# A chunked state-space scan on one core: the weighting of X by time steps and the gating by z placed on Pool

## The chip, the core and the metric

The kernel runs on one core of a Trainium2 chip. A core has five engines with a queue of instructions each, in order: TensorE (PE in the profile; its weight loads are PEld), VectorE (DVE), ScalarE (ACT), GpSimd (POOL, called Pool here) and SyncE (SP, which here only issues DMAs). Engines wait for one another by semaphores alone. The metric is the time of one execution on the device in microseconds; the time of a kernel is the median of its runs.

## The reference, cut to what matters

The program is two transformer-like blocks over 1024 tokens of width 1024: a Mamba-2-like mixer with a Fourier branch, then attention and a mixture of experts. The part that matters here is the state-space mixer of the first block, over eight chunks of 128 tokens:

```
y_f = scan(xs, dt_f, ...)            # forward in time
y_b = flip(scan(flip(xs), dt_b, ...))  # backward in time
# inside a scan: xc = x * dt;  y_diag = (C B^T . L) xc;  y_off = C prev_state . exp(cum)
y = y_f + y_b + d_skip * xs
gated = y * silu(z)
out = gated * rsqrt(mean(gated^2)) * norm_w
```

`x * dt` (24 heads of 64 columns, one dt for each token and head, for either direction) and `y * silu(z)` are the two products that the change places on another engine.

## The kernel before, in words

`state_space` (L979) runs after the transforms of the stage before. It goes over 8 chunks `c` and in each over 4 groups `g` of 6 heads; `n = 4c + g` counts iterations 0 to 31. All loads, products and vector work are written out once, in the order of the loop at L1199, and each engine takes from that order its own instructions. What an iteration `n` holds, engine by engine:

- DVE: `gather(n-1)` (L1135) adds the finished product from PSUM to y; `vector_step(n-1)` steps the state (L1159 scales H, two tiles in SBUF; L1161 adds the product in PSUM); `weights(n+1)` (L1079) makes two weight tiles M from E and the masked pairs, all in SBUF; `differences(n+2)` (L1061) is six small instructions whose two tensors lie in SBUF. At g = 0 follows `gate(c-1)` (L1166), y times z, 128 by 1536. At g = 2 follow `norm(c-1)` (L1180, L1184), `timed(0, c+1)` (L1087), X times the forward dt, 128 by 1536, and `vector_pairs(c+1)` (L1050), which reads PSUM. At g = 3 follows `timed(1, c+1)`, the same for the backward dt.
- PE: `from_states(n)` (L1098, L1099), `within_chunk(n)` (24 small products of M with the timed X, L1122; it waits for M of n and for both `timed` of its chunk), `tensor_step(n)` (L1152), `both(n)` (L1127; it waits for `scale(n)` and ends what `gather(n)` waits for).
- ACT: `scale(n)` (L1110), `exponents(n+2)` (L1069, behind the differences), at g = 0 `roots(c-1)` (L1173, L1175; it waits for the gate's semaphore `z_used`) and at g = 2 the issue of `store(c-1)` (L1189), behind the norm. `scale(n+1)` stands behind `roots` in this queue.
- Pool: `skip_and_weigh(c+1)` alone, at g = 2 of each chunk from 1 on: L1142 (X times the decay, into `xd`; it waits for X of the chunk) and L1145 (X times the skip weight, into the y tile; it waits until the store of chunk c-1 has landed, as that tile is used again).
- SP: `load_sums(n+2)` (L1018, behind earlier differences), at g = 1 `load_chunk(c+1)` (L1025, L1030) and `load_z(c)` (L1035, which waits for `z_used`).

Tiles are double: chunk c uses buffer c % 2. Before the loop (L1197, L1198) the first two chunks' `skip_and_weigh` are on Pool, and on DVE two sets of differences, `timed(0,0)`, `timed(1,0)`, the pairs and the first M. The quoted lines are those that decide who waits:

```
pe.wait_ge(*M_done.at(n + 1))            # within_chunk, L1115
pe.wait_ge(*timed_done.at(2 * c + 2))    # L1116
act.wait_ge(*z_used.at(c + 1))           # roots, L1169
sp.wait_ge(*z_used.at(c))                # load_z, L1034
pool.wait_ge(*stored[b].at(c // 2))      # skip_and_weigh, L1144
```

Of the kernel before, what the change touches and what calls it, by code (L numbers as in the profile page):

```python
# [7 lines left out]
ALU, ACT, AX = mybir.AluOpType, mybir.ActivationFunctionType, mybir.AxisListType  # L8
# [4 lines left out]
DF, DS, NBC, NST = 512, 1536, 4, 128  # L13
NH, HP, HG = 24, 64, 6
# [97 lines left out]
def over(ap, axis, n):  # L112
    a = ap.unsqueeze(axis)
    shape = list(a.shape)
    shape[axis] = n
    return a.to_broadcast(shape)


def heads(ap):
    return ap.rearrange("p (h d) -> p h d", d=HP)  # L120
# [858 lines left out]
def state_space(core, dram, tables):  # L979

    pe, dve, act, pool, sp = core.pe, core.dve, core.act, core.pool, core.sp
    mats = tables["mats"]
    with Stage(core) as s:
        t = {k: s.sb("s_" + k, [P, NT + NC, 2 * NH]) for k in ("dt", "ec", "dec", "et")}
        t.update({k: s.sb("s_" + k, [P, NT, NH]) for k in ("gap", "back")})
        Xs = [s.sb(f"s_X{b}", [P, DS + NBC * NST]) for b in range(2)]
        xds = [s.sb(f"s_xd{b}", [P, DS]) for b in range(2)]
        H, HB = s.sb("s_H", [P, DS]), s.sb("s_HB", [P, NT, DS])
        with Stage(core) as before:
# [4 lines left out]
        xfs = [[s.sb(f"s_xf{b}{w}", [P, DS]) for w in range(2)] for b in range(2)]  # L994
        E = [s.sb(f"s_E{b}", [P, HG, P]) for b in range(2)]
        M = [[s.sb(f"s_M{b}{w}", [P, HG, P]) for w in range(2)] for b in range(2)]
        yts = [s.sb(f"s_y{b}", [P, DS]) for b in range(2)]
        y2 = [s.sb(f"s_y2{w}", [P, 384]) for w in range(2)]
        sq, skip, nw = s.sb("s_sq", [P, 384]), s.sb("s_skip", [P, NH]), s.sb("s_nw", [P, DS])
        zt = s.sb("s_z", [P, DS])  # L1000
        ss, sd, rs = (s.sb(f"s_{k}", [P, NBC]) for k in ("ss", "sd", "rs"))
        rows_in, xb_in, X_in, z_in, stored = s.dma("s_norm_rows_in"), s.pair("s_xb_in"), s.pair("s_X_in"), s.dma("s_z_in"), s.pair("s_mix_stored")
        sums_in = s.pair("s_sums_in")
        cb_summed, cb_done = s.sem("cb_summed"), s.sem("cb_done")
        diffed, E_done, M_done, timed_done, off_summed, scaled, summed, gathered = (s.sem("s_" + k) for k in (
            "diffed", "E_done", "M_done", "timed", "y_off_summed", "y_off_scaled", "y_summed", "y_gathered"))
        skipped, weighed, stepping, stepped = (s.sem("s_" + k) for k in ("skipped", "weighed", "H_summed", "H_stepped"))
        vec, z_used, squared, rooted, gated = (s.sem("s_" + k) for k in ("gate_vec", "z_used", "squared", "rooted", "gated"))
        MASK = (mats[:, C_LE, :], mats[:, C_GE, :])
        N = NBC * NT  # L1010
        col = lambda k, c, a, n=1: t[k][:, c, a:a + n]
# [25 lines left out]
        def tensor_pairs(c):  # L1037
            if c:
                pe.wait_ge(*cb_done.at(c))
            pe.wait_ge(*xb_in[c % 2].at(c // 2 + 1))  # L1040
            for g in range(NBC):
                last = pe.matmul(core.bank[:, 0, 128 * g:128 * g + 128], xb[c % 2][:, g, :], xb[c % 2][:, NBC + g, :], start=True, stop=True)
            last.then_inc(*cb_summed.up())

        def vector_pairs(c):
            dve.wait_ge(*cb_summed.at(c + 1))
            if c >= 2:
                dve.wait_ge(*M_done.at(4 * c - 4))
            for w in range(2):
                last = dve.tensor_tensor(cbs[c % 2][:, w, :, :], core.bank[:, 0, :].rearrange("p (g n) -> p g n", g=NBC),  # L1050
                                         over(MASK[w], 1, NBC), ALU.mult)
            last.then_inc(*cb_done.up())

        def differences(n):

            c, g = n // NBC, n % NBC
            dve.wait_ge(*sums_in[n % 2].at(n // 2 + 1))
            if n >= 2:
                dve.wait_ge(*M_done.at(n - 1))
            for h in range(HG):  # L1060
                last = dve.scalar_tensor_tensor(out=E[n % 2][:, h, :], in0=sums[n % 2][:, 0, h, :], scalar=col("gap", c, HG * g + h),  # L1061
                                                in1=sums[n % 2][:, 1, h, :], op0=ALU.subtract, op1=ALU.min)
            last.then_inc(*diffed.up())

        def exponents(n):
            c, g = n // NBC, n % NBC
            act.wait_ge(*diffed.at(n + 1))
            for h in range(HG):
                last = act.activation(E[n % 2][:, h, :], E[n % 2][:, h, :], ACT.Exp, bias=col("back", c, HG * g + h))  # L1069
            last.then_inc(*E_done.up())  # L1070

        def weights(n):
            c, g = n // NBC, n % NBC
            dve.wait_ge(*E_done.at(n + 1))
            dve.wait_ge(*cb_done.at(c + 1))
            if n >= 2:
                dve.wait_ge(*summed.at(n - 1))
            for w in range(2):
                last = dve.tensor_tensor(M[n % 2][w][:], E[n % 2][:], over(cbs[c % 2][:, w, g, :], 1, HG), ALU.mult)  # L1079
            last.then_inc(*M_done.up())  # L1080

        def timed(w, c):
            b = c % 2
            dve.wait_ge(*X_in[b].at(c // 2 + 1))
            if c >= 2:
                dve.wait_ge(*summed.at(4 * c - 4))
            dve.tensor_tensor(heads(xfs[b][w][:]), heads(Xs[b][:, 0:DS]), over(col("dt", c, NH * w, NH), 2, HP), ALU.mult).then_inc(*timed_done.up())  # L1087

        def from_states(n):

# [46 lines left out]
        def skip_and_weigh(c):  # L1137
            b = c % 2
            pool.wait_ge(*X_in[b].at(c // 2 + 1))
            if c >= 2:  # L1140
                pool.wait_ge(*stepping.at(4 * c - 4))
            pool.tensor_tensor(heads(xds[b][:]), heads(Xs[b][:, 0:DS]), over(col("dec", c, 0, NH), 2, HP), ALU.mult).then_inc(*weighed.up())  # L1142
            if c >= 2:
                pool.wait_ge(*stored[b].at(c // 2))  # L1144
            pool.tensor_tensor(heads(yts[b][:]), heads(Xs[b][:, 0:DS]), over(skip[:], 2, HP), ALU.mult).then_inc(*skipped.up())  # L1145
# [15 lines left out]
            dve.tensor_tensor(state, state, core.bank[:, 1, 0:384], ALU.add).then_inc(*stepped.up())  # L1161

        def gate(c):
            dve.wait_ge(*z_in.at(c + 1))
            dve.wait_ge(*gathered.at(4 * c + 4))
            dve.tensor_tensor(yts[c % 2][:], yts[c % 2][:], zt[:], ALU.mult).then_inc(*z_used.up())  # L1166

        def roots(c):
            act.wait_ge(*z_used.at(c + 1))  # L1169
# [24 lines left out]
        load_chunk(1), load_z(0)  # L1194
        pool.wait_ge(*rows_in.at(2))
        dve.wait_ge(*rows_in.at(2))
        tensor_pairs(0), skip_and_weigh(0), skip_and_weigh(1)  # L1197
        differences(0), exponents(0), differences(1), exponents(1), timed(0, 0), timed(1, 0), vector_pairs(0), weights(0)  # L1198
        for n in range(N + 1):  # L1199
            c, g = n // NBC, n % NBC  # L1200
            if n:
                gather(n - 1), vector_step(n - 1)
            if n < N:
                from_states(n), scale(n), within_chunk(n), tensor_step(n), both(n)
            if n + 1 < N:
                weights(n + 1)
            if n + 2 < N:
                load_sums(n + 2), differences(n + 2), exponents(n + 2)
            if g == 0 and c:
                gate(c - 1), roots(c - 1)  # L1210
            if g == 1 and c:
                if c + 1 < NT:
                    load_chunk(c + 1)
                if c < NT:
                    load_z(c)
            if g == 1 and c + 1 < NT:
                tensor_pairs(c + 1)
            if g == 2 and c:
                norm(c - 1), store(c - 1)
                if c + 1 < NT:  # L1220
                    skip_and_weigh(c + 1)
            if g >= 2 and c + 1 < NT:
                timed(g - 2, c + 1)
            if g == 2 and c + 1 < NT:
                vector_pairs(c + 1)
# [1586 lines left out]
def late(core, dram, tables):  # L2812

    pool, act, sp = core.pool, core.act, core.sp
    with Stage(core) as s:
# [17 lines left out]
        def bring_back():  # L2833
# [15 lines left out]
           "iqT": (NAH, 2 * HD, SEQ), "dkT": (2, HD, SEQ), "ikT": (2, HD, SEQ), "ofoxT": (512, SEQ), "odsaT": (512, SEQ), "x2": (SEQ, D), "h2": (SEQ, D),  # L2849
           "y": (SLOT_TILES * P, D)}  # L2850
STAGES = (project_first, state_space, attentions, late)


# [30 lines left out]
```

## Time and profile before

| | before |
|---|---|
| time, median of 3 runs (lowest to highest) | 3227.93 us (3226.97 to 3234.61) |
| the profiled execution: its span, first to last instruction | 3227.8 us |
| the scan (L1042 to L1189) in that span | 823 us to 1135 us |
| busy in the span: PE, DVE, ACT, POOL | 86%, 69%, 39%, 17% |

The span is the whole of the profiled execution's own time as far as the profile shows it, and 0.1 us below the median. Starts are microseconds from the span's start. A row of the time line gives start, length, engine, line, what is written from what, shapes and the count of merged instructions; in brackets stands the idle time of the engine ahead of it and what ended that. Rows of several instructions run from the first start to the last end, and a VectorE instruction's recorded length overlaps its successor's by about 0.08 us.

### The profile page before, as it was taken

How to read it: one execution, taken by the hardware profiler on the slowest of the kernel's cores; microseconds unless marked ns; L12 is line 12 of the kernel's file. 1: busy time of each engine (PE TensorE's matmuls, PEld its weight loads, DVE VectorE, ACT ScalarE, POOL GpSimd, SP SyncE). 2: the span in 40 equal slices, each digit the busy share in tenths (PEclk: the TensorE clock that was granted, in tenths of full speed). 3: DMA queues.
4: the chain of work that ended last, by engine and by line, in shares of the span. 5: the costliest groups of instructions: out<-in, count | busy, mean ns of one | idle time of the engine just before them, and what ended most of it. 6: DMA issues, size and time to landing. Idle time of an engine off the chain costs nothing.

```text
span 3227.8 us, 35683 instructions
## 1 busy us (share of the span) xinstructions
PE 2773.2 (86%) x13092; PEld 2222.7 (69%) x13092; DVE 2216.2 (69%) x2968; ACT 1273.7 (39%) x2076; POOL 560.4 (17%) x347
## 2 busy tenths in 40 slices
PE   6999999979588789699889958787798499999992
PEld 3777777755366568578767847676687478888882
DVE  5699965526688746744726979942643499999985
ACT  3222221110266621222224116564332277777772
POOL 1432310000111100001200035454220011111102
PEclk9999999989788889899999979999899599999996
DMA  6233347534355361234452274021535499999996
GB/s 215 98 116 113 108 171 241 189 131 143 135 202 181 115 247 57 80 107 120 110 128 69 76 155 93 21 50 50 209 118 184 189 376 412 417 413 414 412 374 229
DMA packets 257399, 586.34 MB, mean 182 GB/s; under 512 B 27525, under 2 KB 158581, under 8 KB 240962
## 3 DMA queue, kind: packets, MB, share of 16 engines
q1 hardware_dynamic: 184786, 453.20, 38.8%
q0 software_dynamic: 31392, 68.38, 7.2%
q10 hardware_dynamic: 41040, 62.40, 5.3%
q8 instruction: 108, 1.77, 0.2%
q14 instruction: 73, 0.60, 0.1%
HBM read 463.26 MB, written 120.65 MB: 181 GB/s over the span
## 4 chain that ended last, share of the span: by engine, by line


## 5 line engine op out<-in xcount | busy, mean ns | idle before, releaser
L2535 DVE TENSOR_TENSOR e_low<-e_raw,e_high 128x4096 fp32r<-128x4096 f32 x99 | 437.9, 4424 | 69.9 <-ACT e_high L2529 69.8
L2529 ACT ACTIVATE e_high<-e_raw 128x4096 fp32r<-128x4096 f32 x99 | 359.6, 3634 | 31.3 <-DVE weight L2486 24.9
L134 PE MATMUL banks<-h_high,w 128*128 128x512 f32 (+1 forms) x1088 | 308.5, 367 | 9.1 <-POOL w L362 4.4
L134 PE MATMUL banks<-p_w_high,p_high 128*128 128x512 f32 (+1 forms) x640 | 250.1, 391 | 14.7 <-DVE p_w_low L1591 14.7
L134 PE MATMUL banks<-p_w_low,p_high 128*128 128x512 f32 (+1 forms) x640 | 245.9, 384 | 0.0
L134 PE MATMUL banks<-p_w_high,p_low 128*128 128x512 f32 (+1 forms) x640 | 245.6, 384 | 0.0
L134 PEld LDWEIGHTS banks<-h_high,w 128*128 128x128 f32 x1088 | 195.1, 190 | 48.5 <-POOL w L362 4.8
L134 PE MATMUL banks<-e_high,e_xhigh 128*128 128x512 f32 x528 | 211.4, 400 | 9.6 <-issue 7.2
L493 DVE SCALAR_TENSOR_TENSOR acc<-img,taps,acc 128x1024 f32<-128x1024 f32 x160 | 209.8, 1311 | 5.7
L134 PE MATMUL banks<-e_high,e_xlow 128*128 128x512 f32 x528 | 207.8, 394 | 0.0
L134 PE MATMUL banks<-e_low,e_xhigh 128*128 128x512 f32 x528 | 207.4, 393 | 0.0
L134 PE MATMUL banks<-h_low,w 128*128 128x512 f32 (+1 forms) x544 | 198.2, 364 | 0.0
L2666 POOL DMA_INDIRECT e_x<-h,ids x33 | 87.2, 2641 | 494.6 <-PE banks L144 459.1
L1490 DVE TENSOR_SCALAR_CACHE_REDUCE c_rows<-c_rows,i_cand 128x384 bf16<-128x384 f32 (+5 forms) x186 | 168.9, 943 | 2.4 <-DVE i_cand L1502 0.3
L2069 POOL TENSOR_TENSOR a_P<-a_P,a_rc 128x2048 f32<-128x2048 f32 (+7 forms) x64 | 134.9, 2110 | 112.2 <-DVE a_rc L2061 111.5
L134 PEld LDWEIGHTS banks<-p_w_high,p_high 128*128 128x128 f32 x640 | 123.5, 193 | 37.2 <-issue 15.1
L1122 PE MATMUL banks<-s_xf,s_M 128*128 128x64 f32 x768 | 107.3, 306 | 48.5 <-DVE s_M L1079 25.8
L1122 PEld LDWEIGHTS banks<-s_xf,s_M 128*128 128x128 f32 x768 | 107.2, 222 | 60.1 <-DVE s_M L1079 26.9
L134 PEld LDWEIGHTS banks<-p_w_high,p_low 128*128 128x128 f32 x640 | 123.1, 192 | 23.9
L134 PEld LDWEIGHTS banks<-p_w_low,p_high 128*128 128x128 f32 x640 | 123.5, 193 | 21.8
L1069 ACT ACTIVATE s_E<-s_E,s_back 128x128 f32<-128x128 f32 x192 | 59.5, 390 | 158.5 <-DVE s_E L1061 158.5
L134 PEld LDWEIGHTS banks<-e_high,e_xhigh 128*128 128x128 f32 x528 | 100.8, 191 | 30.4 <-issue 10.5
(496 smaller groups left out, 6468.5 us busy)
## 6 DMA issues: line engine op xcount, KB each, us to landing
e_raw<-in_exp_w SPq DMA_DIRECT2D x99, 2048.0 KB, 10.6
s_sums<-cumT SPq DMA_DIRECT2D x32, 768.0 KB, 4.3
w_raw<-in_w_in SPq DMA_DIRECT2D x20, 1024.0 KB, 6.5
s_X<-xtok SPq DMA_DIRECT2D x19, 1024.0 KB, 7.6
p_raw<-in_w_in SPq DMA_DIRECT2D x18, 1024.0 KB, 6.7
y<-e_y ACTq DMA_DIRECT2D x33, 512.0 KB, 10.9
xbcT<-res ACTq DMA_DIRECT2D x20, 640.0 KB, 2.9
xtok<-xt ACTq DMA_DIRECT2D x20, 640.0 KB, 4.1
```

What stands on the lines that cost most here:

```text
L134: last = pe.matmul(out, a, b, start=start and n == 0, stop=stop and n == len(pairs) - 1)
L493: dve.scalar_tensor_tensor(out=grid, in0=src, scalar=wt, in1=grid, op0=ALU.mult, op1=ALU.add).then_inc(*tapped.up())
L1069: last = act.activation(E[n % 2][:, h, :], E[n % 2][:, h, :], ACT.Exp, bias=col("back", c, HG * g + h))
L1122: pe.matmul(core.bank[:, y0, HP * h:HP * h + HP], M[n % 2][w][:, h, :], xfs[c % 2][w][:, c0:c0 + HP], start=h == 0 and w == 0, stop=False)
L1490: dve.tensor_scalar(self.junk[n][:, 0:P * (j + 1)], self.score[j], threshold, 0.0, op, ALU.add, accum_out=count).then_inc(*self.found.up())
L2069: pool.tensor_tensor(both, both, over(rc[b][:], 2, L), ALU.mult).then_inc(*scaled.up())
L2529: act.activation(self.high[p % HIGHS][:], self.raw[p % RAWS][:], ACT.Copy).then_inc(*self.high_done.up())
L2535: dve.tensor_tensor(self.low[p % HIGHS][:], self.raw[p % RAWS][:], self.high[p % HIGHS][:].bitcast(F32), ALU.subtract).then_inc(*self.low_ ...
L2666: pool.indirect_dma_start(out=x[b][:], out_offset=None, in_=dram["h2"], in_offset=bass.IndirectOffsetOnAxis(ap=ids[:, m:m + 1].bitcast(U32 ...
```

## The change

The two `timed` products of a chunk and its `gate` are issued on Pool in place of DVE, with their waits. In Pool's queue a chunk's order is then: `gate(c-1)` at g = 0; L1142, L1145 and `timed(0, c+1)` at g = 2; `timed(1, c+1)` at g = 3. Ahead of the loop both `timed` of chunk 0 come first on Pool, then the two `skip_and_weigh`; those of chunk 1 follow at once, with the wait for X of chunk 1 alone. No other engine's instructions or order change, and no DMA is moved.

```diff
         def timed(w, c):
             b = c % 2
-            dve.wait_ge(*X_in[b].at(c // 2 + 1))
+            pool.wait_ge(*X_in[b].at(c // 2 + 1))
             if c >= 2:
-                dve.wait_ge(*summed.at(4 * c - 4))
-            dve.tensor_tensor(heads(xfs[b][w][:]), heads(Xs[b][:, 0:DS]), over(col("dt", c, NH * w, NH), 2, HP), ALU.mult).then_inc(*timed_done.up())
+                pool.wait_ge(*summed.at(4 * c - 4))
+            pool.tensor_tensor(heads(xfs[b][w][:]), heads(Xs[b][:, 0:DS]), over(col("dt", c, NH * w, NH), 2, HP), ALU.mult).then_inc(*timed_done.up())
...
         def gate(c):
-            dve.wait_ge(*z_in.at(c + 1))
-            dve.wait_ge(*gathered.at(4 * c + 4))
-            dve.tensor_tensor(yts[c % 2][:], yts[c % 2][:], zt[:], ALU.mult).then_inc(*z_used.up())
+            pool.wait_ge(*z_in.at(c + 1))
+            pool.wait_ge(*gathered.at(4 * c + 4))
+            pool.tensor_tensor(yts[c % 2][:], yts[c % 2][:], zt[:], ALU.mult).then_inc(*z_used.up())
...
-        tensor_pairs(0), skip_and_weigh(0), skip_and_weigh(1)
-        differences(0), exponents(0), differences(1), exponents(1), timed(0, 0), timed(1, 0), vector_pairs(0), weights(0)
+        tensor_pairs(0)
+        differences(0), exponents(0), differences(1), exponents(1), timed(0, 0), timed(1, 0), skip_and_weigh(0), skip_and_weigh(1), vector_pairs(0), weights(0)
```

## Rows read from the trace of the kernel before

**Rows 1.** The page's first part: busy time, share of the span, instructions of each engine
```profile
PE 2773.2 (86%) x13092; PEld 2222.7 (69%) x13092; DVE 2216.2 (69%) x2968; ACT 1273.7 (39%) x2076; POOL 560.4 (17%) x347
```

**Rows 2.** Stretches: length, busy time of each engine, granted clock, DMA; scan, one chunk
```profile
823.00:1135.00 312.00, 233.71 (x1152) 179.21 (x1152) 250.68 (x432) 180.19 (x663) 45.14 (x17) 0.81 0.46 165
...
942.50:976.50 34.00, 29.32 (x145) 22.57 (x145) 30.36 (x55) 22.72 (x83) 5.52 (x2) 0.85 0.51 186
```

**Rows 3.** Groups of the scan, DVE and POOL: busy us, mean ns; idle before, releaser
```profile
L1087 DVE TENSOR_TENSOR s_xf<-s_X,s_dt 128x1536 f32<-128x1536 f32 x16 | 27.9, 1747 | 0.0
...
L1166 DVE TENSOR_TENSOR s_y<-s_y,s_z 128x1536 f32<-128x1536 f32 x8 | 14.0, 1748 | 0.0
...
L1145 POOL TENSOR_TENSOR s_y<-s_X,s_skip 128x1536 f32<-128x1536 f32 x8 | 22.9, 2868 | 99.6 <-DMA mix<-s_y 99.6
L1142 POOL TENSOR_TENSOR s_xd<-s_X,s_dec 128x1536 f32<-128x1536 f32 x8 | 22.1, 2765 | 267.3 <-DMA s_nw<-in_ssd_norm_w 160.6 <-DMA s_X<-xtok 106.6
```

**Rows 4.** Time line of one chunk, norm to norm: DVE, ACT, Pool and PE
```profile
944.83 1.75 DVE L1087 TENSOR_TENSOR s_xf<-s_X,s_dt 128x1536 f32<-128x1536 f32 x1
944.94 0.33 ACTq L1189 DMA_DIRECT2D mix<-s_y  x1
...
946.50 1.28 DVE L1050 TENSOR_TENSOR s_cb<-banks,mats 128x512 f32<-128x512 f32 x2
947.70 0.54 DVE L1135 TENSOR_TENSOR s_y<-s_y,banks 128x384 f32<-128x384 f32 x1
...
948.69 2.76 POOL L1145 TENSOR_TENSOR s_y<-s_X,s_skip 128x1536 f32<-128x1536 f32 x1 [16.51 <-DMA mix<-s_y]
948.74 0.55 DVE L1161 TENSOR_TENSOR s_H<-s_H,banks 128x384 f32<-128x384 f32 x1
949.21 3.92 DVE L1079 TENSOR_TENSOR s_M<-s_E,s_cb 128x768 f32<-128x768 f32 x2
...
954.63 1.74 DVE L1087 TENSOR_TENSOR s_xf<-s_X,s_dt 128x1536 f32<-128x1536 f32 x1
...
956.30 0.54 DVE L1135 TENSOR_TENSOR s_y<-s_y,banks 128x384 f32<-128x384 f32 x1
956.48 5.36 PE L1122 MATMUL banks<-s_xf,s_M 128*128 128x64 f32 x24 [3.57 <-issue]
...
957.81 1.82 DVE L1079 TENSOR_TENSOR s_M<-s_E,s_cb 128x768 f32<-128x768 f32 x2
...
961.13 1.75 DVE L1166 TENSOR_TENSOR s_y<-s_y,s_z 128x1536 f32<-128x1536 f32 x1
...
963.01 0.51 ACT L1173 ACTIVATE s_sq<-s_y 128x384 f32<-128x384 f32 x1
...
965.81 0.56 DVE L1135 TENSOR_TENSOR s_y<-s_y,banks 128x384 f32<-128x384 f32 x1 [2.93 <-PE banks L1127]
...
966.90 2.79 PE L1122 MATMUL banks<-s_xf,s_M 128*128 128x64 f32 x24
967.10 2.56 ACT L1110 ACTIVATE s_y<-banks,s_ec 128x64 f32<-128x64 f32 x12
...
971.71 0.55 DVE L1135 TENSOR_TENSOR s_y<-s_y,banks 128x384 f32<-128x384 f32 x1 [0.53 <-PE banks L1127]
...
978.88 1.75 DVE L1087 TENSOR_TENSOR s_xf<-s_X,s_dt 128x1536 f32<-128x1536 f32 x1
```

**Rows 5.** Time line of the scan's start: DVE, Pool, PE
```profile
838.34 13.31 DVE L1061 SCALAR_TENSOR_TENSOR s_E<-s_sums,s_gap 128x128 f32<-128x128 f32 x12 [17.89 <-DMA s_nw<-in_ssd_norm_w]
838.36 2.76 POOL L1142 TENSOR_TENSOR s_xd<-s_X,s_dec 128x1536 f32<-128x1536 f32 x1 [160.61 <-DMA s_nw<-in_ssd_norm_w]
...
846.61 2.80 POOL L1145 TENSOR_TENSOR s_y<-s_X,s_skip 128x1536 f32<-128x1536 f32 x1
...
858.17 5.38 PE L1122 MATMUL banks<-s_xf,s_M 128*128 128x64 f32 x24 [25.77 <-DVE s_M L1079]
```

**Rows 6.** Time line of DVE in chunk 1, a hold that begins beside L1159
```profile
895.31 3.85 DVE L1079 TENSOR_TENSOR s_M<-s_E,s_cb 128x768 f32<-128x768 f32 x2
```

## The prediction

> **What bounds the kernel now.** I read the page first: over the whole span TensorE is the busiest engine and VectorE second [rows 1], but that is a mean over stages, and the change touches one of them. So next the stretches: the scan is 312 us of the span; in a chunk of 34.00 us VectorE works 30.36 us, TensorE 29.32, Pool 5.52 [rows 2]. Then the groups [rows 3]: 16 `timed` and 8 `gate` on VectorE, some 1.75 us each, and Pool's two operations of the same size, some 2.8 us each. Last the time line of one chunk [rows 4], from the end of one norm (944.83, where the next instruction issues) to the next (978.88): 34.05 us. There are six such chunks, as six of the eight L1145 stand behind a norm and two at the start.
>
> The reader should see this chain in it. VectorE works without a gap from 944.83 to 961.13: `timed(0)` 1.67, pairs 1.20, front of an iteration (gather, state) 1.51, M and differences 5.42, `timed(1)` 1.67, one more iteration without hindrance 4.83 (1.51 + 3.32); together 16.30. The differences release the exponents, behind these ScalarE does the roots from 963.01 and only then, at 967.10, the scale that the next product waits for; the gather of that product starts at 971.71. This leg is 10.58 us. From there VectorE works through to the norm's end, 7.17 us. 16.30 + 10.58 + 7.17 = 34.05.
>
> A second path is almost as long: the first 24 products of a chunk wait for `timed(1)` (956.30), start at 956.48 with TensorE idle for 3.57 us ahead of them, and take 5.36 us where the same 24 take 2.79 later; the gather behind them is at 965.81, 9.33 us after their start, and the next at 971.71, 5.90 later [rows 4]. The gate, at 961.13, is on neither path: when it ends ScalarE still works on the exponents, and VectorE then waits 2.93 us anyway. So **the gate is free today**, and the two `timed` are 3.34 us of the chain in each chunk.
>
> **What Pool costs VectorE.** The same rows hold the price of what is added. In rows 5 four Pool operations follow one another without a gap, each some 2.76 us, and beside them VectorE's 12 differences take 13.31 us, where 12 take 3.2 (six take 1.58: 3.32 without the M pair's 1.74) [rows 4, 5]. VectorE passes one small instruction for each Pool operation and is **held for some 2.5 us by each** ((13.31 - 3.2) / 4). In the loop, L1145 at 948.69 holds the M pair: M and differences take 5.42 for 3.32, a hold of 2.10; beside it L1161, with one operand in PSUM, keeps its 0.55 us [rows 4]. In chunk 1 a Pool operation that starts beside L1159 makes the M pair 3.85 us for 1.82, a hold of 2.03 [rows 6]. What is held is work whose two tensors lie in SBUF: differences, M, L1159, the norm.
>
> **The change part by part.**
>
> *timed, in the loop.* Removed from VectorE: 2 x 1.67 = 3.34 us of the chain. Added on Pool: two operations behind L1145, of the form of L1142, 2.76 us each [rows 3, 5]. L1145 waits for the store, which starts at 944.94 and lets it go at 948.69, 3.8 us behind the norm; so the three run back to back in some 8.3 us. Against them VectorE has M, six differences and little in PSUM, as in rows 5. I take 2.5 us for each of the three (L1145 held 2.1 so far, with part of it beside L1161, which without `timed(0)` now comes ahead of it): 7.5 for 2.1, so +5.4. Bounds: 2.03 [rows 6] and the whole 2.76 each. I take 2.5, because rows 5 are the same queue of Pool operations without a gap. TensorE's first 24 products would start at about 3.8 + 8.3 + 0.6 (the M in flight) + 0.2 = 12.9 us behind the norm where it is 11.65 today, and the gather behind them at 22.2 where it is 20.98. That alone would give 22.2 + 5.90 + 7.17 = 35.3.
>
> *gate, in the loop.* It leaves a place where it cost nothing. On Pool it starts behind the gather that it waits for, beside L1159, ahead of M and of the differences that it used to follow. Cover for the first 0.47 us is L1161; then it holds the M pair. Price: 2.76 - 0.47 = 2.3, bounds 2.03 [rows 6] and 2.76. Queued behind it are M and the differences, so the exponents, so the roots: the gate itself is ready earlier, but ScalarE's queue has the exponents first, so nothing is gained. SyncE's load of z waits for the gate, and the sums behind it in SyncE's queue are for differences two iterations on: nothing, and at most the gate's own shift of some 3 us if that cover were gone. L1142 stays where VectorE waits for the gather anyway: nothing either; if that wait went, it would cost its 2.1 to 2.5.
>
> So the first leg becomes 1.20 + 2 x 4.83 + 7.5 + 2.3 = 20.7 us in place of 16.30, the other two stay 10.58 and 7.17: **38.4 us a chunk, +4.4, over six chunks +26.4**. This path is longer than the one through TensorE (35.3), so it decides.
>
> *The start and chunk 0.* Today the first M follows on 12 differences held by four Pool operations, two `timed` and the pairs, and the first products start at 858.17 [rows 5]. With the change Pool has eight operations without a gap (both chunks' `timed` too, as those of chunk 1 wait for a load alone): from 838.36 to some 860.4. VectorE has then passed eight differences; four more (1.05), the pairs (1.20) and M (1.74) end at 864.4, against 858.0: +6.4. In chunk 0 the two `timed` no longer lengthen two iterations: 7.70 goes to 6.03, and 6.50 to 5.90, which is as short as TensorE makes one: -2.2. Its gate holds M: +2.3. Together +6.5. Bounds: 3 less, if only what is awaited at once holds VectorE, 1 more.
>
> *The end.* The last gate takes 2.76 for 1.75, but needn't follow the state's step: +0.5.
>
> *Sum.* 26.4 + 6.5 + 0.5 = +33.4. The profiled execution took 3227.8 us, 0.1 below the median; 3227.93 + 33.4 = **3261.3 us**.
>
> One rule is weighed against a row. Pool does 128 by 1536 in 2.76 us where VectorE takes 1.75: a ratio of 1.58 [rows 3, 5]. The Trainium skill, GPSIMD Engine Reference, section 4.1 Engine selection, speaks against this move: an elementwise operation with two inputs is about twice as slow on GpSimd as on VectorE. By it an operation would take an estimated 3.5 us; the rows above decide, with 2.76, and the fourth rival says what the doubled time would do.
>
> **The rivals.** First, *faster*: Pool does not hold VectorE where the operations are moved to. Place: the 16.30 us behind the norm; price: the 3.34 removed; it decides from the point where a moved `timed` holds VectorE for less than the 1.67 that it frees. The leg through TensorE must then shrink too, as it does if the clock stays at the upper level at the head of the chunk (5.90 for 9.33): 12.3 + 5.90 + 5.90 + 7.17 = 31.3, and six times -2.8, with some -6 at the start, is 3205. For it: VectorE is the busiest engine of the chunk [rows 2]. Against it: no hold in the rows is under 2.0. 0.06.
>
> Second, *no change*: the holds are small, but Pool's queue (store, L1145, two `timed`) sets the head of the chunk: 12.3 + 9.33 + 5.90 + 7.17 = 34.7, +0.65 a chunk, +4 in the loop and about nothing at the start: 3232. 0.10.
>
> Third, *slower still*: TensorE waits longer ahead of the product behind the roots, and its granted clock falls there as well. At the head of a chunk the same 24 products take 5.36 for 2.79, as at 1.2 for 2.4 GHz, behind 3.57 us of idle time; in the walk it idles some 2.3 us at the second place. Price some 1.3 us a chunk, +8: 3269. 0.12.
>
> Fourth, by twice VectorE's time: 0.74 more for each added operation, 2.2 a chunk and 3 at the start: some +16, 3277. 0.02.
>
> **How the numbers follow.** The walk has 0.70, with its own range of 3251 to 3272: the holds at 2.03 each give 2.03 x 4 - 2.10 - 3.34 = +2.7 a chunk and some 3251 in all, the whole 2.76 gives +5.6 and 3269, and some more for the start. The range for 8 in 10 is 3240 to 3276: it leaves out the first two rivals, 0.16, and the tip of the fourth. A difference of 0.3%, 9.7 us, is about what a measurement of this kernel can tell from no change: faster 0.06, same 0.10, slower 0.84.
>
> **What would show it.** In the profile after: Pool at 2.76 us for `s_xf` and the gate; eight of its operations in a row at the start and the first L1122 near 864.5; in the chunk L1145 and two `s_xf` back to back; the M pair at some 4 us twice a chunk, differences with single ones near 2.8; ScalarE's roots later behind the norm by some 4 us; 38 to 39 us from norm to norm. Wrong it would be if differences keep their 0.34 us beside Pool, if Pool's operations wait for VectorE and stretch instead, or if the first 24 products of a chunk take 2.8 us.

## The result, and the profile after

| | before | after |
|---|---|---|
| time, median of 4 runs side by side (lowest to highest) | 3228.78 us (3226.97 to 3234.61) | 3272.24 us (3269.08 to 3273.88) |
| ratio, with its 95% interval | 1 | 1.0133 (1.0118 to 1.0147) |
| span of the profiled execution | 3227.8 us | 3271.3 us |

The kernel became 43.5 us slower; the forecast was 33.4 us slower. First the page's line on busy time, the same line as [rows 1]:

```profile
PE 2788.8 (85%) x13092; PEld 2229.0 (68%) x13092; DVE 2243.9 (69%) x2944; ACT 1274.3 (39%) x2076; POOL 637.2 (19%) x371
```

VectorE has 24 instructions fewer and is busy for 27.7 us longer. The stretch of the scan, whose counts are those of [rows 2] but for the 24 products (length; busy PE, PEld, DVE, ACT, POOL with counts; granted clock; DMA), and the groups of the moved and the held operations (busy us, mean ns; idle time and its releaser) say why:

```profile
823.00:1180.00 357.00, 244.92 (x1152) 185.34 (x1152) 278.90 (x408) 180.22 (x663) 123.50 (x42) 0.78 0.40 145
```

```profile
L1061 DVE SCALAR_TENSOR_TENSOR s_E<-s_sums,s_gap 128x128 f32<-128x128 f32 x192 | 118.0, 681 | 16.9 <-DMA s_nw<-in_ssd_norm_w 16.9
...
L1087 POOL TENSOR_TENSOR s_xf<-s_X,s_dt 128x1536 f32<-128x1536 f32 x16 | 44.5, 2800 | 161.5 <-DMA s_nw<-in_ssd_norm_w 161.5
...
L1166 POOL TENSOR_TENSOR s_y<-s_y,s_z 128x1536 f32<-128x1536 f32 x8 | 29.3, 3660 | 67.0 <-DVE s_y L1135 67.0
...
L1145 POOL TENSOR_TENSOR s_y<-s_X,s_skip 128x1536 f32<-128x1536 f32 x8 | 25.0, 3130 | 111.5 <-DMA mix<-s_y 111.5
```

The reader should see that held time is counted as busy time. The 24 products, 41.9 us of VectorE's 250.68 [rows 2, 3], are gone, and yet it is busy for 278.90 us: the instructions that stayed cost it 70.1 us more. A difference takes 681 ns in the mean, where six together take 1.65 us when nothing holds them. On Pool the two `timed` take 2.80 us each, as forecast, but **the gate takes 3.66**, and L1145, with the same form as L1142, 3.13.

Next the time line of the start (start, length, engine, line, operation, count; in brackets the idle time ahead and what ended it), for [rows 5]:

```profile
838.36 23.32 DVE L1061 SCALAR_TENSOR_TENSOR s_E<-s_sums,s_gap 128x128 f32<-128x128 f32 x12 [16.94 <-DMA s_nw<-in_ssd_norm_w]
838.37 5.52 POOL L1087 TENSOR_TENSOR s_xf<-s_X,s_dt 128x1536 f32<-128x1536 f32 x2 [161.54 <-DMA s_nw<-in_ssd_norm_w]
...
854.92 5.57 POOL L1087 TENSOR_TENSOR s_xf<-s_X,s_dt 128x1536 f32<-128x1536 f32 x2
...
864.86 5.38 PE L1122 MATMUL banks<-s_xf,s_M 128*128 128x64 f32 x24 [31.71 <-DVE s_M L1079]
```

Eight Pool operations follow one another from 838.37 to 860.49, and the 12 differences end 1.2 us after the last of them. The first products start at 864.86 where they started at 858.17: 6.7 us later, against 6.4 forecast.

Then one chunk in the loop, for [rows 4]:

```profile
995.62 0.17 DVE L1180 RECIPROCAL s_rs<-s_sd 128x4 f32<-128x4 f32 x1
997.95 1.28 DVE L1050 TENSOR_TENSOR s_cb<-banks,mats 128x512 f32<-128x512 f32 x2
...
1000.67 1.82 DVE L1079 TENSOR_TENSOR s_M<-s_E,s_cb 128x768 f32<-128x768 f32 x2
1001.77 3.34 POOL L1145 TENSOR_TENSOR s_y<-s_X,s_skip 128x1536 f32<-128x1536 f32 x1 [18.25 <-DMA mix<-s_y]
1002.41 9.17 DVE L1061 SCALAR_TENSOR_TENSOR s_E<-s_sums,s_gap 128x128 f32<-128x128 f32 x6
...
1005.07 5.57 POOL L1087 TENSOR_TENSOR s_xf<-s_X,s_dt 128x1536 f32<-128x1536 f32 x2
...
1010.74 5.36 PE L1122 MATMUL banks<-s_xf,s_M 128*128 128x64 f32 x24 [5.97 <-issue]
1011.50 0.54 DVE L1135 TENSOR_TENSOR s_y<-s_y,banks 128x384 f32<-128x384 f32 x1
...
1012.18 3.64 POOL L1166 TENSOR_TENSOR s_y<-s_y,s_z 128x1536 f32<-128x1536 f32 x1 [1.54 <-DVE s_y L1135]
...
1013.50 3.99 DVE L1079 TENSOR_TENSOR s_M<-s_E,s_cb 128x768 f32<-128x768 f32 x2 [0.41 <-ACT s_E L1069]
...
1019.12 0.56 DVE L1135 TENSOR_TENSOR s_y<-s_y,banks 128x384 f32<-128x384 f32 x1
...
1020.88 0.51 ACT L1173 ACTIVATE s_sq<-s_y 128x384 f32<-128x384 f32 x1
...
1022.74 4.16 DVE L1061 SCALAR_TENSOR_TENSOR s_E<-s_sums,s_gap 128x128 f32<-128x128 f32 x6
...
1029.86 0.56 DVE L1135 TENSOR_TENSOR s_y<-s_y,banks 128x384 f32<-128x384 f32 x1 [2.96 <-PE banks L1127]
...
1034.70 0.17 DVE L1180 RECIPROCAL s_rs<-s_sd 128x4 f32<-128x4 f32 x1
```

From reciprocal to reciprocal this chunk takes 39.08 us. VectorE's leg runs from 997.95, where the norm has ended, to 1019.12, where the next iteration's gather follows on the differences: 21.2 us. In it six differences take 9.17 us beside L1145 and two `timed`, and the M pair 3.99 beside the gate. From there to the gather at 1029.86, behind exponents, roots, scale and product, it is 10.7 us, and 7.2 to the next norm's end. L1142 holds six differences here as well (4.16 at 1022.74), but VectorE then still waits 2.96 us for the product, so that this hold costs nothing.

**Where the 43.4 us went**, by the first instruction of the norm, L1180, in both traces: the first norm is at 916.97 for 908.39 (+8.6; forecast +6.5 for the start and chunk 0); from there to the seventh it is 237.0 us for 203.5, six chunks of 39.5 for 33.9 (+33.5; forecast +26.4); and the last chunk takes 17.35 for 16.05 (+1.3; forecast +0.5). 8.6 + 33.5 + 1.3 = 43.4. The scan, which begins at 838.3 in both traces, holds the whole of it.

### The profile page after: what moved, and what is told of

Same layout as the page of the kernel before. It is cut to its first block, busy times and chain, and to the rows that moved or that the text cites. A ratio compares the mean times of both kernels' runs of the same rounds, so it can differ in the third digit from the quotient of the medians.

```text
span 3271.3 us, 35683 instructions
## 1 busy us (share of the span) xinstructions
PE 2788.8 (85%) x13092; PEld 2229.0 (68%) x13092; DVE 2243.9 (69%) x2944; ACT 1274.3 (39%) x2076; POOL 637.2 (19%) x371
## 4 chain that ended last, share of the span: by engine, by line
## 5 line engine op out<-in xcount | busy, mean ns | idle before, releaser
L134 PEld LDWEIGHTS banks<-p_w_high,p_high 128*128 128x128 f32 x640 | 123.4, 193 | 37.3 <-issue 15.2
L1061 DVE SCALAR_TENSOR_TENSOR s_E<-s_sums,s_gap 128x128 f32<-128x128 f32 x192 | 118.0, 681 | 16.9 <-DMA s_nw<-in_ssd_norm_w 16.9
## 6 DMA issues: line engine op xcount, KB each, us to landing
y<-e_y ACTq DMA_DIRECT2D x33, 512.0 KB, 10.7
```

Of the source, the lines that this page charges most:

```text
L134: last = pe.matmul(out, a, b, start=start and n == 0, stop=stop and n == len(pairs) - 1)
```

## The experiments

The theory, called H in the expectations: a Pool operation that reads SBUF holds VectorE's work on two SBUF tensors for nearly its own length. The main rival, called Q: Pool only delivers later, so that what waits for `timed` or the gate is late. "A chunk" below is a sixth of the time between the first and the seventh norm (L1180 in the kernel before); it is 33.9 us before, 39.5 after. The scan itself begins between 834.9 and 838.8 us in these profiles, as the stages ahead of it vary, so the first norm is given from the scan's first difference (L1061): it is 70.05 us before, 78.61 after.

| kernel | us, median | ratio to before (95%) | first difference to first norm, us | a chunk, us |
|---|---|---|---|---|
| e1: only `timed` on Pool | 3245.83 | 1.0055 (1.0036 to 1.0074) | 73.77 | 36.6 |
| e2: only the gate on Pool | 3258.15 | 1.0096 (1.0068 to 1.0124) | 76.25 | 37.3 |
| e3: before, Pool with three idle products more | 3269.82 | 1.0133 (1.0111 to 1.0155) | 69.67 | 41.2 |
| e4: before, Pool with six fills more | 3226.98 | 1.0001 (0.9991 to 1.0011) | 70.08 | 34.1 |
| e5: after, gate behind the differences | 3262.14 | 1.0113 (1.0096 to 1.0129) | 77.04 | 38.6 |
| e6: after, `timed` ahead of the store's wait | 3250.53 | 1.0074 (1.0057 to 1.0090) | 78.46 | 35.8 |
| e7: after, roots one iteration later | 3264.39 | 1.0120 (1.0103 to 1.0137) | 74.83 | 38.7 |
| e8: before, roots one iteration later | 3229.11 | 1.0002 (0.9993 to 1.0012) | 68.60 | 33.8 |
| e10: before, skip behind the gate | 3226.73 | 0.9990 (0.9981 to 1.0000) | 69.51 | 33.6 |
| e11: before, Pool with four copies more, a single run | 3251.69 | | 70.09 | 38.6 |

The kernel before had medians of 3226.96 to 3228.88 us beside them. e9 is read in the scan alone, below.

**e1 and e2: one part alone.** In e1 the gate is VectorE's again, in e2 both `timed` are, with the order ahead of the loop that belongs to each.

```diff
 e1, against after, in gate (its two waits go with it):
-            pool.tensor_tensor(yts[c % 2][:], yts[c % 2][:], zt[:], ALU.mult).then_inc(*z_used.up())
+            dve.tensor_tensor(yts[c % 2][:], yts[c % 2][:], zt[:], ALU.mult).then_inc(*z_used.up())
 e2, against after, in timed (its waits go with it):
-            pool.tensor_tensor(heads(xfs[b][w][:]), ...
+            dve.tensor_tensor(heads(xfs[b][w][:]), ...
```

> Only the two products by time steps go to Pool, the gate stays on VectorE. Holding theory (a Pool operation that reads SBUF holds VectorE's operations on two SBUF tensors): VectorE's leg behind the norm is 1.2 + 2 x 4.83 + 7.5 = 18.4 us for 16.3, so 36.2 us from norm to norm, six times +2.1, and some +4 at the start: 3244 to 3250. Queue theory (only the later end of Pool's queue costs, TensorE's first products of a chunk wait for it): the head of the chunk 1.25 us later, 35.3 us a chunk: 3238 to 3241.

> Only the gate goes to Pool. Holding theory: it stands ahead of M and the differences and holds the M pair 2.2 to 2.7 us, in chunk 0 and in six more, so 36.3 to 36.7 us from norm to norm, and some 1 us at the end: 3245 to 3250. Queue theory: no product of TensorE waits for the gate, and the roots have it no later than today: 3228 to 3231.

e1 gave 3245.83, in H's range: `timed` costs 2.7 us a chunk although it leaves VectorE. e2 gave 3258.15, above both ranges: alone the gate costs more than `timed` alone. Chunk 0 of e2 in the time line:

```profile
889.35 3.62 POOL L1166 TENSOR_TENSOR s_y<-s_y,s_z 128x1536 f32<-128x1536 f32 x1 [39.53 <-DVE s_y L1135]
890.18 4.48 DVE L1079 TENSOR_TENSOR s_M<-s_E,s_cb 128x768 f32<-128x768 f32 x2
894.58 4.16 DVE L1061 SCALAR_TENSOR_TENSOR s_E<-s_sums,s_gap 128x128 f32<-128x128 f32 x6
895.83 2.77 POOL L1142 TENSOR_TENSOR s_xd<-s_X,s_dec 128x1536 f32<-128x1536 f32 x1 [2.85 <-DMA s_X<-xtok]
...
907.20 2.93 PE L1127 MATMUL banks<-s_y,mats 128*128 128x384 f32 x4 [5.17 <-ACT s_y L1110]
```

Two holds follow one another here. The gate is 3.62 long and holds the M pair for 2.66 us (4.48 for 1.82). That pushes the differences to where L1142 starts, and they are held for 2.5 (4.16 for 1.66). So the exponents and roots are late, and the product behind them waits 5.17 us and then takes 2.93. The prediction had put L1142 down at nothing. The parts' costs do not add: e1 is 18.9 us above before, e2 31.2, both together 43.5.

**e3, e4 and e11: Pool's work alone.** Into the kernel before, behind L1145, come operations whose results nobody reads: products with the skip weight (e3), fills with zero (e4), copies (e11).

```diff
+            if c >= 2:
+                for k in range(3):                     # e4: 6, e11: 4
+                    if idled.n >= 2:
+                        pool.wait_ge(*idled.at(idled.n - 1))
+                    pool.tensor_tensor(heads(idle[idled.n % 2][:]), heads(nw[:, 0:23 * HP]), over(skip[:, 0:23], 2, HP), ALU.mult).then_inc(*idled.up())
 e4: pool.memset(idle[idled.n % 2][:], 0.0).then_inc(*idled.up())
 e11: pool.tensor_copy(idle[idled.n % 2][:], nw[:, 0:23 * HP]).then_inc(*idled.up())
```

> The kernel before, with three more Pool operations of the form of the weighting (1472 for 1536 columns, into a tile that nobody reads) behind Pool's second operation in six chunks; nothing waits for them and nothing leaves VectorE. Holding theory: some 2.4 us of hold each in VectorE's leg, six times 7.2: 3265 to 3275, and differences of 2.8 us each beside them. Queue theory: nobody waits for Pool, so 3228 to 3231.

> The kernel before, with six Pool fills of a tile that nobody reads (1472 columns, some 1.3 us each, so about as long in sum as three products) at the same place. They write SBUF and read nothing. If the hold needs a Pool operation that reads SBUF: 3228 to 3231, and the differences keep 0.34 us. If any Pool operation on SBUF holds VectorE: 3260 to 3275.

> The kernel before, with four Pool copies of a constant tile (1472 columns, one input that is read) into a tile that nobody reads, at the place of the three products of the earlier run. If any reading Pool operation holds VectorE: differences beside them with lengths near the copy's own, and some 6 us a chunk more, 3255 to 3270. If only operations with two inputs hold: differences at 0.34 us and 3228.

The time lines of e3, e4 and e11 in one chunk each (lines of the code behind L1000 are shifted by one, so L1062 is the difference and L1080 is M):

```profile
954.73 6.38 DVE L1080 TENSOR_TENSOR s_M<-s_E,s_cb 128x768 f32<-128x768 f32 x2
...
956.92 9.35 POOL L1151 TENSOR_TENSOR s_idle<-s_nw,s_skip 128x1472 f32<-128x1472 f32 x3
...
961.03 6.44 DVE L1062 SCALAR_TENSOR_TENSOR s_E<-s_sums,s_gap 128x128 f32<-128x128 f32 x6
```

```profile
951.13 7.65 POOL L1151 MEMSET s_idle<- 128x1472 f32 x6
...
952.79 1.65 DVE L1062 SCALAR_TENSOR_TENSOR s_E<-s_sums,s_gap 128x128 f32<-128x128 f32 x6
```

```profile
952.39 7.05 POOL L1151 COPY s_idle<-s_nw 128x1472 f32<-128x1472 f32 x4
...
955.26 5.11 DVE L1062 SCALAR_TENSOR_TENSOR s_E<-s_sums,s_gap 128x128 f32<-128x128 f32 x6
```

In e3 nothing waits for the added products, and VectorE keeps all its own; still the kernel is 42.9 us slower, as much as the change itself, and M and differences take 12.8 us, for 5.4 in the kernel before and 3.3 without any hold. In e4 Pool works for 7.65 us beside the same differences and they keep 1.65. So the hold is shown with no data late, and Pool's being busy is not enough for it: what Pool does in SBUF decides. e11 says that one input is enough: differences of 5.11 us, 38.6 a chunk, though its time, 3251.69 in a single run, is below the range expected; a copy is only 1.76 us long. The Trainium skill, SBUF — State Buffer, section SBUF: two separate sides, says that GpSimd and VectorE share a pair of ports that one of them has for a whole instruction, and that a VectorE operation with two inputs in SBUF is concerned only against a GpSimd operation that reads SBUF. With that e4 (1.65 us beside fills) against e3 and e11 (6.44 and 5.11 beside operations that read) agrees.

**e5 and e7: is it the gate's place, or the roots behind it?** e5 makes the gate wait for the differences that it stood behind on VectorE. e7 issues the roots one iteration later, and so behind the next scale; e8 does the same to the kernel before.

```diff
 e5, in gate:
+            if c < NT - 1:
+                pool.wait_ge(*diffed.at(4 * c + 7))
 e7 against after, e8 against before:
-                gate(c - 1), roots(c - 1)
+                gate(c - 1)
+            if c and (g == 1 or n == N):
+                roots(c - 1)
```

> The changed kernel, where Pool's gate also waits for the differences of its iteration, so that it holds nothing and runs while VectorE waits for TensorE. If the gate costs by holding M ahead of the exponents: VectorE's leg loses 2.5 us, but the roots now wait for a gate of 3.6 us behind the differences, 1.9 us more on ScalarE's leg; some 38.6 us a chunk for 39.5: 3262 to 3268. If the place of the gate does not matter: 3272 as now.

> The changed kernel with ScalarE's roots one iteration later, behind the scale and the exponents that now wait for them. If the chain of a chunk runs from the held VectorE through exponents, roots and scale: the second gather of a chunk comes 5.9 us behind the first, some 35.2 us a chunk, 3244 to 3250. If it runs through the head of the chunk on TensorE, or through VectorE alone: 3268 to 3273.

> The kernel before with the same move of the roots. By the time line of before the path through TensorE's first products and the path through the roots end together (gather at 965.81 + 5.90 = 971.71), so nothing is gained: 3226 to 3230. If the roots alone set it, some 1 us a chunk: 3220 to 3224.

e5 gave 3262.14, in its range: 10.1 us less than after. Its time line in one chunk:

```profile
969.24 1.83 DVE L1079 TENSOR_TENSOR s_M<-s_E,s_cb 128x768 f32<-128x768 f32 x2 [0.41 <-ACT s_E L1069]
...
972.72 3.43 POOL L1168 TENSOR_TENSOR s_y<-s_y,s_z 128x1536 f32<-128x1536 f32 x1 [6.34 <-DVE s_E L1061]
...
976.18 0.52 ACT L1175 ACTIVATE s_sq<-s_y 128x384 f32<-128x384 f32 x1 [1.65 <-POOL s_y L1168]
```

The M pair is free again at 1.83, but now ScalarE waits 1.65 us for the gate. About 0.9 us a chunk and 1.6 us in chunk 0 come back, no more: the hold on M has become a wait of the roots.

e7 missed. With the roots out of the way the step from gather to gather behind them is 7.8 us for 10.7 in the chunk read, and yet the kernel is only 7.9 us faster than after. Its time line shows who took the rest:

```profile
1014.86 3.53 POOL L1142 TENSOR_TENSOR s_xd<-s_X,s_dec 128x1536 f32<-128x1536 f32 x1 [6.10 <-DMA s_X<-xtok]
1015.69 4.16 DVE L1061 SCALAR_TENSOR_TENSOR s_E<-s_sums,s_gap 128x128 f32<-128x128 f32 x6
...
1025.84 0.18 DVE L1180 RECIPROCAL s_rs<-s_sd 128x4 f32<-128x4 f32 x1 [0.66 <-ACT s_sd L1175]
...
1031.28 0.56 DVE L1135 TENSOR_TENSOR s_y<-s_y,banks 128x384 f32<-128x384 f32 x1 [1.82 <-PE banks L1127]
```

The hold by L1142 (differences 4.16 for 1.66) is the one that in after lay ahead of a wait of 2.96 us. With the product early that wait is gone, the hold counts, and the norm then waits for the roots. More is lost behind the norm: the roots now stand ahead of the scale of a later product, and in each of the six chunks the first gather behind the norm waits 1.4 to 1.8 us for that product. e8 shows that the new place of the roots by itself neither costs nor gives anything.

**e6: `timed` at once, in place of behind the store.** Both `timed` are issued ahead of L1142 and L1145, and so don't queue behind L1145's wait.

```diff
-                if c + 1 < NT:
+            if g == 2 and c + 1 < NT:
+                timed(0, c + 1), timed(1, c + 1)
+                if c:
                     skip_and_weigh(c + 1)
-            if g >= 2 and c + 1 < NT:
-                timed(g - 2, c + 1)
```

> The changed kernel with another order in Pool's queue: both products by time steps first, as soon as X has landed, then the weighting by decay and, behind the store, the skip. Holding theory: three of the holds move from VectorE's leg behind the norm to the stretch in which VectorE waits 3 to 4 us for TensorE and ScalarE; 35.5 to 36.5 us a chunk, 3247 to 3256. Queue theory (only the late end of the products at the head of a chunk costs): the head is free of them, 34 us a chunk or less: 3235 to 3240, the start's cost alone.

```profile
998.39 2.79 PE L1122 MATMUL banks<-s_xf,s_M 128*128 128x64 f32 x24
...
1011.10 6.29 POOL L1087 TENSOR_TENSOR s_xf<-s_X,s_dt 128x1536 f32<-128x1536 f32 x2 [6.12 <-DMA s_X<-xtok]
1011.91 9.17 DVE L1061 SCALAR_TENSOR_TENSOR s_E<-s_sums,s_gap 128x128 f32<-128x128 f32 x6
```

3250.53, in H's range and 21.7 us faster than after. In these rows of its time line the first 24 products of the chunk take 2.79 us with no idle time ahead (5.36 after 5.97 in the chunk above), but six differences still take 9.17: only the place of the hold has moved, into a leg in which VectorE waited before. In five of the six chunks VectorE no longer waits for any of TensorE's products. How much of the 21.7 us is the place of the holds, and how much TensorE's lateness in after, this run does not separate; H's range reckoned with the place alone.

**e9: the gate's form.** e2 with z replaced by 24 of its values, each spread over 64 columns.

```diff
-            pool.tensor_tensor(yts[c % 2][:], yts[c % 2][:], zt[:], ALU.mult).then_inc(*z_used.up())
+            pool.tensor_tensor(heads(yts[c % 2][:]), heads(yts[c % 2][:]), over(zt[:, 0:NH], 2, HP), ALU.mult).then_inc(*z_used.up())
```

> Only the gate on Pool, but the factor z is replaced by 24 values spread over 64 columns each, the form of the weighting; the product by z itself is left out. In the changed kernel Pool's gate took 3.60 us or more, the weightings of the same size 2.76. If the form makes the difference (a second full tensor to read): 2.76 us without a hold, and the M pair behind it held about 0.85 us less. If place or waiting makes it: 3.6 us as before.

```profile
922.39 2.94 POOL L1166 TENSOR_TENSOR s_y<-s_y,s_z 128x1536 f32<-128x1536 f32 x1 [5.54 <-DVE s_y L1135]
923.22 3.79 DVE L1079 TENSOR_TENSOR s_M<-s_E,s_cb 128x768 f32<-128x768 f32 x2
```

With the form of `timed` the gate takes 2.94 us, where it took 3.62 in e2, and the M pair 3.79 for 4.48: the operation and the hold shrink by the same 0.68 to 0.69. A chunk is 36.3 us for 37.3. The later stages work on this output, so the time of the whole, 3215.32, is not compared.

**e10: can the hold that the kernel before has be moved away?** Its L1145 waits for the gate of VectorE as well, to land in VectorE's wait for the product.

```diff
                 pool.wait_ge(*stored[b].at(c // 2))
+                pool.wait_ge(*z_used.at(c))
```

> The kernel before, where Pool's skip of the next chunk also waits for VectorE's gate, so that it runs while VectorE waits for TensorE. If the hold is the price of Pool's place: the 2.1 us that it takes from M today leave VectorE's leg in six chunks; but the weighting by decay then follows it and holds the next iteration, some 1 us beyond its slack: 1 to 2 us a chunk won, 3215 to 3222. If a Pool operation costs nothing by its place: 3226 to 3231.

```profile
951.97 2.86 PE L1122 MATMUL banks<-s_xf,s_M 128*128 128x64 f32 x24 [1.48 <-issue]
...
958.52 2.76 POOL L1146 TENSOR_TENSOR s_y<-s_X,s_skip 128x1536 f32<-128x1536 f32 x1 [28.64 <-DVE s_y L1167]
961.38 0.56 DVE L1135 TENSOR_TENSOR s_y<-s_y,banks 128x384 f32<-128x384 f32 x1 [3.01 <-POOL s_y L1146]
961.86 2.56 DVE L1160 TENSOR_TENSOR s_H<-s_H,s_et 128x384 f32<-128x384 f32 x1
```

A miss: 3226.73, 0.999 (0.998 to 1.000), not to be told from before. The head of the chunk is better (the 24 products 2.86 for 5.36), but now the gather waits for L1146 itself, and the step of the state (L1160) is held in place of M: 2.56 for 0.55. No kernel of these beats the one before by what can be told.

## Why the prediction was right or wrong

**Which way and by which mechanism: right.** The holds that the prediction priced at 2.5 us for each Pool operation in a row are 9.17 - 1.66 = 7.5 for three, the 7.5 of its sum. The result itself rules out the rivals of a faster kernel and of no change. e3 shows the holds with nothing waiting for Pool, so a late delivery (Q) is not needed for the loss.

**The start: right.** 864.86 against some 864.5. Chunk 0 behind it was not: from the first products to the first norm the change adds 1.9 us, for 0.1 in the sum.

**The path through TensorE: right as far as its first products.** They start 12.79 us behind the norm's end (997.95 to 1010.74), for 12.9, with 5.97 us of idle time ahead and the same 5.36 of length as before.

**Where the missing 10 us lie.** The sum put a chunk's whole change into VectorE's leg, here from the reciprocal to the end of the differences that release the roots, and left the two legs behind it as they were. In the chunk shown the three run from 995.62 to 1018.99, 1029.86 and 1034.70: 23.37, 10.87 and 4.84 us. Over the six chunks that first leg grows by 29.3 us (141.9 for 112.6), for 26.4 forecast. The second leg, from there to the gather of the product behind the roots, grows by 4.7 (67.7 for 63.0), for nothing; the third changes by -0.4. The start and chunk 0 add 2.1 us to their forecast, the end 0.8.

**A failed step: the second leg, left at 10.58.** What the third rival priced came true here. Behind the roots TensorE idles 1.8 to 3.9 us in all six chunks, and the four products there then take 2.1 to 2.9 us for 1.45 before (970.22):

```profile
987.82 2.92 PE L1127 MATMUL banks<-s_y,mats 128*128 128x384 f32 x4 [2.27 <-ACT s_y L1110]
```

The granted clock is 0.51 from 987.82 to 990.75, the lower of TensorE's two levels, and 1.00 in the 1.45 us of before; over the scan it is 0.78 for 0.81 [rows 2]. The products begin 0.5 us sooner behind their scale than before, which takes back a part. In e7, which moves the roots, the product at this place has 0.23 us of idle time ahead and takes 1.56, and the next one, now behind the roots, has 4.85 and takes 2.9 (1028.31). The rival's price was 8 us; the leg grew by 4.7. That the idle time lowers the clock is read from these rows; no run changes it alone.

**A second failed step: the gate's length.** It was put at 2.76 us, by the rows of the two operations that Pool had in the scan, but those take their second factor spread over 64 columns, and the gate reads two full tensors. It takes 3.66 in the mean. At the end, where the last roots wait for it, the error shows whole: +1.3 for +0.5. In the loop it is largely offset by a second error, which is luck: 0.47 us of cover were reckoned, and the gate starts 1.3 us ahead of M (1012.18 and 1013.50), as M also waits 0.41 us for the exponents. So its hold on M is 2.2 us in four chunks and 2.7 in the others, for 2.3, and in those four chunks the first leg takes 23.37 us for 23.0 by the walk. That the length counts is shown by e9: 1.0 us a chunk between the two forms, in e2's setting. The row that would have told stood in the trace of before, far from the scan (group of another stage on Pool):

```profile
L362 POOL TENSOR_TENSOR w<-w_raw,w 128x2048 fp32r<-128x2048 f32 x13 | 61.2, 4711 | 1.0
```

Two full tensors of 2048 columns at 4.71 us are 2.30 ns a column, so 3.53 for 1536. The Trainium skill, GPSIMD Engine Reference, section 4.1 Engine selection, says that an elementwise operation with two inputs is about twice as slow on GpSimd as on VectorE. That fits the gate, with 3.66 / 1.75 = 2.09 times VectorE's time, and not `timed`, with 2.80 / 1.75 = 1.60. By the fourth rival all added operations would have been so long; one of three was.

**A third failed step: L1142 at nothing.** L1142 is free, as the prediction had it, where it meets work ahead of VectorE's wait for the product. What was not foreseen is that VectorE's work slips against it: late enough, and it holds the differences that the exponents, and so the roots, wait for. In after that happened in chunk 5, where the second `timed` was late too, held L1159 (2.65 us for 0.55) and had the gate right behind it:

```profile
1088.27 2.65 DVE L1159 TENSOR_TENSOR s_H<-s_H,s_et 128x384 f32<-128x384 f32 x1
...
1095.82 4.15 DVE L1061 SCALAR_TENSOR_TENSOR s_E<-s_sums,s_gap 128x128 f32<-128x128 f32 x6
...
1097.06 2.76 POOL L1142 TENSOR_TENSOR s_xd<-s_X,s_dec 128x1536 f32<-128x1536 f32 x1 [2.85 <-DMA s_X<-xtok]
```

That chunk takes 41.8 us, the longest of the six (the others 37.7 to 39.7): its first leg is 25.46 us for 23.37, most of the 2.9 that this leg lacks over the six. In chunk 0 it adds 1.5 us to a second M pair, behind the gate's hold on the first:

```profile
894.65 4.47 DVE L1079 TENSOR_TENSOR s_M<-s_E,s_cb 128x768 f32<-128x768 f32 x2
...
902.63 3.31 DVE L1079 TENSOR_TENSOR s_M<-s_E,s_cb 128x768 f32<-128x768 f32 x2 [0.41 <-ACT s_E L1069]
```

**ScalarE's roots: right in direction, a little larger.** They start 22.9 us behind the norm's end (997.95 to 1020.88) for 18.2 before (944.83 to 963.01): 4.7 later, for some 4.

## What to carry to other kernels

A Pool operation that reads SBUF is not off VectorE's path while VectorE works on two SBUF tensors: count one hold of nearly the Pool operation's length for each, less what VectorE spends waiting or on PSUM, and ask which later operation slips beside the next Pool operation, and what TensorE does when its work comes late. Take Pool's time from a row of the same form, operand by operand, not of the same size alone. Before moving work, try idle operations of its form on the target engine: with nothing waiting for them they show whether the engines stand in each other's way.

## What the runs showed of the hardware

- The length of Pool's 128x1536 product depends on the second factor's form: some 2.8 to 2.9 us spread over 64 columns (before, e9), 3.4 to 3.8 as a full tensor (e5, e2, after).
- Fills of Pool, 7.65 us in a row, cost VectorE's differences nothing (1.65); copies with one input, 7.05 in a row, cost them 3.5 us (e4, e11).
- Between two Pool operations in a row VectorE passes about one instruction: its 12 differences end 1.2 us behind the last of eight such operations, which is four differences' time, and ended 2.2 us behind the last of four [rows 5], which is eight differences' time.
- Pool's own operations stretch a little where they meet VectorE: L1145 3.34 us at 1001.77 and L1142 3.53 in e7, for 2.76; both began beside an M pair or a difference of VectorE.
